# Squares between powers on GpSimd, weight casts over both passes, the gate bias in the sum, slots traded, last rows shared

**Trace summary.** The page is one execution under the profiler, slowest core; times in us unless marked ns, Lnnn a source line. Parts: engine busy times, 40 slices in busy tenths (PEclk is TensorE's granted clock), DMA queues, the critical chain, the costliest instruction groups (busy, mean ns, idle before and its releaser), DMA issues.

```text
span 1554.2 us, 21059 instructions; the slowest of 8 cores (1536.9 to 1554.2 us)
## 1 busy us (share of the span) xinstructions
PE 1384.0 (89%) x6630; PEld 652.4 (42%) x6630; DVE 770.1 (50%) x1300; ACT 574.1 (37%) x900; POOL 340.8 (22%) x307
## 2 busy tenths in 40 slices
PE   5786978999999969979989998997997998999896
PEld 1333534555556424434433443443443443344342
DVE  5234517523555435356366356454545636635645
ACT  0343424437677444234225114314423422511430
POOL 0111104105666122032032022012203203202201
PEclk9798998999999979989999998998998999999898
DMA  9998998585654534553562473355454356247332
GB/s 299 239 193 185 199 201 161 149 175 134 152 135 118 179 119 158 195 190 135 185 248 98 147 261 145 137 201 189 151 190 190 136 185 249 97 147 258 149 137 108
DMA packets 111260, 268.99 MB, mean 173 GB/s; under 512 B 5808, under 2 KB 73776, under 8 KB 93744
## 3 DMA queue, kind: packets, MB, share of 16 engines
q1 hardware_dynamic: 77616, 242.47, 45.0%
q0 software_dynamic: 16640, 16.78, 9.4%
q10 hardware_dynamic: 16896, 8.39, 1.9%
HBM read 248.75 MB, written 50.33 MB: 192 GB/s over the span
## 4 chain that ended last, share of the span: by engine, by line
PE 60%; DVE 10%; DMA 9%; issue 6%; POOL 6%; ACT 5%; SPq 2%; DVEq 0%; POOLq 0%; ACTq 0%
PE ps L291 32%; PE ps L298 7%; PE ps L444 6%; PE ps L397 6%; PE ps L327 5%; DMA sb_gw_f<-w_in 4%; POOL sb_S L1003 4%; DMA sb_gt_f<-b_gate_bc 2%; PE ps L407 2%; DVE sb_S L795 2%; ACT sb_sq L559 2%; DMA scr_a<-sb_aTs 2%; DVE sb_xf L813 1%; PE ps L283 1%; SPq L1021 1%
## 5 line engine op out<-in xcount | busy, mean ns | idle before, releaser
L291 PE MATMUL ps<-sb_hT,sb_wb 128*128 128x512 bf16 x2560 | 604.2, 392 | 63.4 <-ACT sb_sg L570 59.3
L291 PEld LDWEIGHTS ps<-sb_hT,sb_wb 128*128 128x128 bf16 x2560 | 256.5, 101 | 389.8 <-issue 107.9
L913 POOL TENSOR_TENSOR sb_small<-sb_small 128x1 f32<-128x1 f32 x96 | 75.5, 787 | 867.4 <-DVE sb_small L622 763.2
L291 PE MATMUL ps<-sb_hT,sb_gluw 128*128 128x512 bf16 x1024 | 235.2, 389 | 17.4 <-DVE sb_gateb L677 10.0
L291 PEld LDWEIGHTS ps<-sb_hT,sb_gluw 128*128 128x128 bf16 x1024 | 102.2, 100 | 140.6 <-issue 32.1
L785 DVE TENSOR_TENSOR sb_s<-sb_s,sb_sg 128x512 bf16<-128x512 bf16 x128 | 56.9, 466 | 178.8 <-ACT sb_sg L570 135.6
L1008 POOL TENSOR_TENSOR sb_t32a<-sb_ys,sb_meanB 128x512 f32<-128x512 bf16 x64 | 79.7, 1256 | 218.9 <-DVE sb_rstdB L867 191.6
L444 PE MATMUL ps<-sb_s,sb_wb 128*128 128x512 bf16 x512 | 120.9, 379 | 0.0
L298 PE MATMUL ps<-sb_ys,sb_wb 128*128 128x512 bf16 x512 | 120.9, 379 | 0.0
L397 PE MATMUL ps<-sb_wb,sb_hT 128*128 128x512 bf16 x512 | 120.9, 379 | 0.0
L896 DVE TENSOR_TENSOR sb_mbt<-ps,sb_sg 128x512 bf16<-128x512 f32 x64 | 44.3, 692 | 142.9 <-PE ps L298 142.9
(11 more groups left out here) (96 smaller groups left out, 1369.5 us busy)
## 6 DMA issues: line engine op xcount, KB each, us to landing
sb_wb<-scr_w SPq DMA_DIRECT2D x128, 1024.0 KB, 6.4
sb_xn<-x SPq DMA_DIRECT2D x32, 512.0 KB, 19.5
sb_xf<-x SPq DMA_DIRECT2D x32, 512.0 KB, 8.0
out<-sb_xf SPq DMA_DIRECT2D x32, 512.0 KB, 3.6
scr_w<-w_in POOLq DMA_DIRECT2D x10, 1024.0 KB, 32.3
sb_ada<-w_ada SPq DMA_DIRECT2D x8, 1024.0 KB, 20.5
sb_gw_f<-w_in SPq DMA_DIRECT2D x4, 2048.0 KB, 41.2
scr_a<-sb_aTs SPq DMA_DIRECT2D x16, 512.0 KB, 16.5
```

What stands on the lines that cost most here:

```text
L291: last = pe.matmul(b[:, :], w[:, kc, (n % 4) * 128:(n % 4) * 128 + 128], h_strip(i, kc), start=(kc == 0), stop=(kc == 7))
L913: pool.tensor_tensor(out=rstd1[k][:, :], in0=tmp1[k][:, :], in1=neghalf[:, 0:1], op=ALU.pow).then_inc(sem["pool_rstd"], 1)
```

**Timings so far.**

| what | value |
|---|---|
| median of 3 runs | 1556.53 us (1553.6 to 1558.72) |
| profiled execution | 1555.98 us; span of its slowest core (core 3) 1554.2 us |
| spans of the eight cores | 1536.9 to 1554.2 us |
| TensorE busy | 1384.0 us, 89%, 6630 matmuls |
| VectorE, ScalarE, GpSimd busy | 770.1, 574.1, 340.8 us |
| granted TensorE clock, slowest core | 0.950 of full |
| copies | 268.99 MB, mean 173 GB/s; casting copies 16.78 MB, 9.4% of the DMA engines' time |
| chain that ended last | PE 60%, DVE 10%, DMA 9%, issue 6%, POOL 6%, ACT 5% |

**Reference program.**

```python
shift, scale, gate = split(c @ w_ada + b_ada)
h = rmsnorm(x, g_pre) * (1 + scale) + shift
val, glu, zA, u, v, zB, gA, gB = split(h @ w_in)           # eight pieces of 1024 columns
a  = val * sigmoid(glu)
yA = silu(layernorm(causal_conv31(a) + conv_b)) * silu(zA) @ w_conv_out
s  = tril(w_s) mixed over 128 positions of layernorm(gelu(v)), + b_s
yB = (gelu(u) * s * silu(zB)) @ w_sgu_out
x  = x + gate * ((sigmoid(gA) * yA + sigmoid(gB) * yB) @ w_o)
out = rmsnorm(x, g_final)
```

**Patch.**

- GpSimd, second pass: for strips after the first, two adds, a power, two adds, a power, two adds, a power, an add, a power, in place of four powers and seven adds. ScalarE: `squares_at` gives the place of each square: strip 0 two after zb 6, then one each after zb 7 and u 0 to u 4; other strips five after zb 3 and one each after zb 4, 5, 6. In strip 0 the statistics stand behind u 7, `high_parts` behind u 6 and `split_sums` behind u 7.
- Casts: one a strip from strip 2 on and one a group in the conv pass, in place of two a strip in strips 1 to 4, one a strip in 5 to 7 and one in each of the first three groups. v's two pieces are issued at strips 5 and 6 in place of strip 0, the first taps built at strip 2 in place of 4.
- SP: `load_x(2)` stands right behind the GLU weights; the first taps are loaded at strip 1; the gate bias comes as row 0 of a zero matrix, loaded into `gateb` early, and the first step of the gate's sum adds it.
- Slots: piece n lies in slot (0, 2, 3, 1)[n % 4]; the first uses of slots 1 and 3 change their waits with it.
- Tail: VectorE makes the four residuals, then finishes rows 2 and 3; ScalarE scales rows 0 and 1 and GpSimd multiplies them by g_final.

```diff
+SLOT = [(0, 2, 3, 1)[n % 4] for n in range(len(STREAM))]
...
+def squares_at(i, place):
+    if i == 0:
+        return {6: (0, 1), 7: (2,), 8: (3,), 9: (4,), 10: (5,), 11: (6,), 12: (7,)}.get(place, ())
+    return {3: (0, 1, 2, 3, 4), 4: (5,), 5: (6,), 6: (7,)}.get(place, ())
...
-        o += [("u", i, j) for j in range(7)]
-        o += [("stat", i, 0), ("stat", i, 1), ("u", i, 7)]
+        n = 8 if i == 0 else 7
+        o += [("u", i, j) for j in range(n)] + [("stat", i, 0), ("stat", i, 1)] + [("u", i, j) for j in range(n, 8)]
...
-            def squares(i):
-                on.wait_ge("ld_y", 16 * (i + 1))
-                for j in range(8):
-                    if j >= 2:
-                        on.wait_ge("pool_s2", 7 * i + j - 1 if j > 2 else 7 * i + 1)
-                    elif i > 0:
+            def squares(i, place):
+                for j in squares_at(i, place):
+                    on.wait_ge("ld_y", 16 * (i + 1))
+                    if j > 2:
+                        on.wait_ge("pool_s2", 7 * i + j - 2)
+                    if i > 0:
                         on.wait_ge("dve_lnmul", 8 * i)
...
-                    if j == 3:
-                        squares(i)
+                    squares(i, j)
...
-                    if j == 4:
+                    squares(i, 8 + j)
+                    if j == (6 if i == 0 else 4):
                         high_parts(i)
...
+            for u in range(2):
+                on.wait_ge("pool_rstd", 4 * NT + 32 + 4 * (NT - 1) + u + 1)
+                act.activation(out=xf_[u][:, :], in_=xf_[u][:, :], func=AF.Copy,
+                               scale=rstd1[u]).then_inc(sem["act_fin"], 1)
...
                     if kc == 0:
-                        dve.tensor_scalar(out=gateb[:, sl], in0=gt_f[0][:, sl], scalar1=col(C_C, 0), scalar2=None,
-                                          op0=ALU.mult).then_inc(sem["dve_gacc"], 1)
+                        on.wait_ge("ld_bgate", 16)
+                        dve.scalar_tensor_tensor(out=gateb[:, sl], in0=gt_f[0][:, sl], scalar=col(C_C, 0),
+                                                 in1=gateb[:, sl], op0=ALU.mult,
+                                                 op1=ALU.add).then_inc(sem["dve_gacc"], 1)
...
             def gate_rows():
-                on.wait_ge("ld_bgate", 16)
...
-                    dve.tensor_tensor(out=gateb[:, sl], in0=bank("mod", 0, 3 + half)[:, :], in1=gt_f[0][:, sl],
-                                      op=ALU.add).then_inc(sem["dve_gate"], 1)
+                    dve.tensor_copy(out=gateb[:, sl], in_=bank("mod", 0, 3 + half)[:, :]
+                                    ).then_inc(sem["dve_gate"], 1)
...
-                    if j == 5:
+                    if j == (7 if i == 0 else 5):
                         split_sums(i)
...
-            out_rows_of(NT - 1)
+            residual(NT - 1, 0)
+            residual(NT - 1, 1)
+            rank2 = residual(NT - 1, 2)
+            rank3 = residual(NT - 1, 3)
+            finish_rows(NT - 1, 2, rank2)
+            finish_rows(NT - 1, 3, rank3)
...
-                if i == 0:
-                    on.wait_ge("pool_cast", 4)
-                    for half in range(2):
-                        pool.dma_start(out=vw[half].ap(), in_=win_piece("v", half)
-                                       ).then_inc(sem["ld_w%d" % half], 16)
-                elif i < 5:
-                    cast()
-                    on.wait_ge("pe_val", 8 * i + 2)
-                    cast()
-                if i == 4:
+                if i == 2:
                     for m in range(4):
                         build_taps(m)
-                if i >= 5:
+                if i in (5, 6):
+                    pool.dma_start(out=vw[i - 5].ap(), in_=win_piece("v", i - 5)
+                                   ).then_inc(sem["ld_w%d" % (i - 5)], 16)
+                if i >= 2:
                     cast()
...
-                if g < 3:
-                    cast()
+                cast()
             for i in range(NT):
-                if i > 0:
-                    for u in range(4):
-                        rstd(u, 5)
                 for j in range(1, 8):
+                    if i > 0 and j in (3, 5, 7):
+                        rstd((j - 3) // 2, 5)
                     on.wait_ge("act_sq", 8 * i + j + 1)
...
+                if i > 0:
+                    rstd(3, 5)
...
+                if u < 2:
+                    on.wait_ge("act_fin", u + 1)
+                    pool.tensor_tensor(out=xf_[u][:, :], in0=xf_[u][:, :], in1=gfin[:, :],
+                                       op=ALU.mult).then_inc(sem["pool_fin"], 1)
...
                 if n == 0:
                     on.wait_ge("pe_mix", 56)
-                elif n == 1:
+                elif n == 3:
                     on.wait_ge("act_vn", 32)
-                elif n < 4:
+                elif n < 3:
                     on.wait_ge("pe_v", 64)
...
+            for u in range(4):
+                load_x(2, u)
             on.wait_ge("dve_cast", 4)
...
             load_gt(1)
+            sp.dma_start(out=gateb.ap(), in_=bgate_d).then_inc(sem["ld_bgate"], 16)
...
-                elif i == 3:
-                    on.wait_ge("dve_gacc", 14)
-                    sp.dma_start(out=gt_f[0].ap(), in_=bgate_d).then_inc(sem["ld_bgate"], 16)
-                    load_taps(0)
-                    load_taps(1)
```

More of the change, by code:

```diff
@@ L26 @@
         "act_xn", "act_vn", "act_hT", "act_sg", "act_v", "act_conv", "act_zb", "act_u", "act_sq", "act_hi", "act_sqrt",
-        "act_za", "act_ysilu", "act_gb", "act_ga",
+        "act_za", "act_ysilu", "act_gb", "act_ga", "act_fin", "pool_fin",
         "dve_init", "dve_ada", "dve_mod", "dve_hT", "dve_stat", "dve_xn", "dve_aT", "dve_wsm", "dve_cb",
@@ L135, in build_nc @@
     wada_d = dt_in("w_ada", [D, 3 * D])
-    bgate_d = dt_in("b_gate_bc", [128, D])
+    bgate_d = dt_in("b_gate_row", [128, D])
     win_d = dt_in("w_in", [D, 8 * D])
@@ L307, in piece @@
                 n = STREAM_AT[(i, name, half)]
-                on.wait_ge("ld_wb%d" % (n % 4), 16 * (n // 4 + 1))
-                return wb[n % 4]
+                on.wait_ge("ld_wb%d" % SLOT[n], 16 * (n // 4 + 1))
+                return wb[SLOT[n]]
             def mix(g, h):
@@ L425, in tensor_program @@
                     in_proj("zb", i, j, w)
-                for j in range(7):
+                before = 8 if i == 0 else 7
+                for j in range(before):
                     in_proj("u", i, j, piece(i, "u", j // 4))
@@ L434, in tensor_program @@
                               stop=True).then_inc(sem["pe_stat"], 1)
-                in_proj("u", i, 7, piece(i, "u", 1))
+                for j in range(before, 8):
+                    in_proj("u", i, j, piece(i, "u", 1))
                 for j in range(8):
@@ L548, in high_parts @@
                     act.activation(out=hilo[2 * k][:, :], in_=src[:, :], func=AF.Copy).then_inc(sem["act_hi"], 1)
[L550 to L555 removed]
+            def squares(i, place):
[4 more added lines that the diff above has]
+                    if i > 0:
                         on.wait_ge("dve_lnmul", 8 * i)
[L557 removed]
+                    else:
                         on.wait_ge("dve_mix", 64)
@@ L1086, in load_piece @@
                     on.wait_ge("cast%d" % k, 16)
-                sp.dma_start(out=wb[n % 4].ap(), in_=scr_w[k]).then_inc(sem["ld_wb%d" % (n % 4)], 16)
+                sp.dma_start(out=wb[SLOT[n]].ap(), in_=scr_w[k]).then_inc(sem["ld_wb%d" % SLOT[n]], 16)
             def load_y(i):
@@ L1109, in store_out @@
             def store_out(i, u):
-                on.wait_ge("dve_fin", 4 * i + u + 1)
+                if i < NT - 1:
+                    on.wait_ge("dve_fin", 4 * i + u + 1)
+                elif u < 2:
+                    on.wait_ge("pool_fin", u + 1)
+                else:
+                    on.wait_ge("dve_fin", 4 * i + u - 1)
                 sp.dma_start(out=rows_of(out_rows, i, u), in_=xf_[u].ap()).then_inc(sem["st_xf%d" % u], 16)
@@ L1136, in sync_program @@
             for i in range(NT):
-                if i + 2 < NT:
+                if 0 < i < NT - 2:
                     for u in range(4):
                         load_x(i + 2, u)
+                if i == 1:
+                    load_taps(0)
+                    load_taps(1)
                 if i == 3:
@@ L1146, in sync_program @@
                     load_gt(2 * i + 3)
-                elif i == 3:
-                    on.wait_ge("dve_gacc", 14)
-                    sp.dma_start(out=gt_f[0].ap(), in_=bgate_d).then_inc(sem["ld_bgate"], 16)
-                    load_taps(0)
-                    load_taps(1)
-                else:
+                elif i > 3:
                     for kc in range(2 * i - 8, 2 * i - 6):
@@ L1252 @@
     bs_bc = np.broadcast_to(inputs["b_sgu"][0][:, local].reshape(1, 1024), (128, 1024))
-    bgate_bc = np.broadcast_to(inputs["b_ada"][0][2 * D:].reshape(1, D), (128, D))
+    bgate_row = np.zeros((128, D), np.float32)
```

(3 more changed lines are left out.)

1 line of the change is left out of this document (removed).

**Estimate beforehand.** TensorE's waits, chiefly 59.3 us of input projections on ScalarE's Silu of zb and three waits in the first pass, were taken as the bound; 80 + 13.5 + 30 - 4 + 2.6 = 122 off 1556 gave 1434 us, range 1412 to 1466.

**After the run.** Change in run time: -6.1%.

The changed kernel takes 1460.59 us (median of four runs, 1455.08 to 1475.10) beside 1557.62 before: a ratio of 0.939, interval 0.932 to 0.947. The forecast was 1434, range 1412 to 1466. In some runs of some kernels the cores of a die have a lower granted clock for much of the time and the run is longer; medians and ratios here leave such runs out. The profile is of the longest of the four runs; its spans go from 1437.4 to 1473.5 us. Its two longest cores, 6 and 7, had less clock in the first pass than the rest, so I read the rows on core 3 (1450.5), as before, and take times of stages as medians over the eight cores.

What follows compares the result with a forecast made beforehand.

Steps and rivals of the forecast that it cites:

- strip 0: Strip 0 of the second pass: traded slots and new order of squares and statistics gain 13.5 us, bounds 11 to 16.
- the conv pass: Conv pass: eight casts where three stood lose 4 us, bounds 0 to 9.
- the last rows: Tail: two finishes of 1.28 us leave VectorE's last chain, gaining 2.6 us, bounds 1.3 to 3.
- the strips: Strips 1 to 7 of the second pass: reordered squares and powers gain 11.4 us each, 80 in all, bounds 64 to 88.
- the first pass: First pass: three TensorE waits and the slow clock behind them go, gaining about 30 us, bounds 24 to 34.
- T: Strips 1 to 7: time when VectorE's output rows end, forecast at 926.7 in the strip read, one microsecond either way.
- the 0.9 for the clock: Strips 1 to 7: half of the 1.9 us a strip that u7 and the statistics gain if full clock holds.
- The upper bound of 88: Strips 1 to 7: largest gain in us over seven strips, from 10.7 plus 1.9 for the clock in each.
- Table loads: Rival, strip 0: five squares between Gelus each cost two loads of 1.28 us, 12.8 us longer, 1447; chance 0.07.
- over 10 us of idle: Sign for the first pass: the forecast is wrong if it still shows this much idle.
- the slower rival: Conv pass: casts starve the loads of R so each of eight groups waits, 1561 us or more; chance 0.02.
- The normalisation: Rival, strips 1 to 7: TensorE waits at gb4 of the conv branch for what it saved, 1514 us; chance 0.05.

Runs made afterwards that it cites:

- e4: Changed kernel with all eight squares in one run behind zb3 in strips 1 to 7, powers still between the adds; 1453.5 us (one run).
- e5: Changed kernel with GpSimd's four powers ahead of the adds again, squares still spread over zb3 to zb6; 1519.6 us (one run).
- e9: Kernel before with one number changed: each square waits for the add two before it, not the one just before; 1535.3 us.
- e8: Changed kernel with the casts' schedule undone: two in strips 1 to 4, one in 5 to 7, three in the conv pass; 1465.0 us.
- e3: Kernel before plus only the new order of squares and powers, with their wait, and strip 0's order; old copies, slots, last rows; 1474.1 us.
- e1: Changed kernel with the last of the fourteen casts held until strip 0's ys has landed; 1458.8 us.
- e6: Changed kernel with mean squared plus variance (L633) as a tensor_scalar with one tensor and two scalars; 1459.5 us.
- e12: Changed kernel with first-pass copies earlier, last cast behind ys, squares in one run, one-input L633, and statistics behind u7 in every strip; 1432.8 us.

**Why the prediction was right, and where not.**

The total lies in the range, 27 us above the forecast. Three of the five terms lie outside their own bounds: strip 0 gained 2.3 for 11 to 16, the conv pass lost 9.1 for 0 to 9, the last rows gained 0.3 for 1.3 to 3. What holds the total is the strips, 82 of the 102 us, and the first pass.

- **Strips 1 to 7: right in size, incomplete in cause.** 11.7 us for 11.4, no wait for the Silu, statistics 0.84 and 1.76 for 0.6 and 1.8, and T where it was reckoned. I reckoned from the rows of the output, so the size did not depend on who carried it. In the parts, u7 came 11.4 us earlier for 10.5, and what lies behind u7 gained 0.3, so most of the 0.9 for the clock did not come. The upper bound of 88 takes 10.7 where the bound given for u7 is 11.7; with that it is 95. But "five squares after zb3 and one each after zb4, zb5 and zb6" carries little alone and costs 1.4 us beside the powers (e4, e5), and the shorter wait of the squares, worth 3.4 us a strip (e9), is not in the working. A cost was left out as well: L633 beside the adds, 1.30 for 0.22.
- **Strip 0: the step that failed.** "The last cast now runs beside it ... so I leave it there, with 2.5 us either way": ys came 6.5 us later on core 3, since the store of ys, which stands before the load that I looked at, took 17.0 us. The two pieces that were "out of its way" stood in the way of that store (e8, e3), and e1 shows the cast as the cause of the delay. The other term is "1.26 + 0.60 + 0.63 + 1.28 + 6.15 + 1.2 = 11.1", which measured 14.8: the durations were those of operations without a busy GpSimd beside them. The two make 10.2 us, the whole miss up to za. The wait of 3.02 us for a weight piece went, but on core 3 one of 1.4 us for an earlier piece came.
- **Table loads: the rival falls.** Gelu's line has eight table loads as before, one a strip; behind a strip's first Gelu none stands between a Square and a Gelu. The rule of the Trainium skill, "ScalarE: Activation LUTs", section "Table sets: the hidden batching unit", that I held against this part has no hold here: by the trace the two functions follow each other without a load.
- **First pass: 26 for 30, inside its bounds.** The three waits went. Taken word for word, the sign "over 10 us of idle" was met all the same: TensorE still waits 19.0 us for w_ada, 7.6 for h and 6.8 for the GLU weights, which it did before too (17.3, 8.9 and 6.3). What I missed is that the copies' new places have a price.
- **Conv pass: mis-sized.** -9.1 for -4 in this profile and -13 to -19 in five kernels with the same copies, where 9 was the bound. I priced the loads of R in a group's middle ("it has half a group, some 10.4 us") and not the first, which follows a store that runs beside two casts: the first of eight groups, cut where ScalarE takes the first v of the next, took 25.7 us for 21.2 (medians; 28.0 to 29.4 in the five). That is half of the loss here. The rest lies in the groups with casts, together 4.6 us in this profile, where 4 was the price. No group waited long enough to make it the slower rival.
- **Last rows: mis-sized.** 0.3 for 2.6; e6 names the 2.0 us.
- **The normalisation took nothing.** e12 moved the statistics behind u7 and still gained 1.1 us a strip.

**What to carry to other kernels.**

Work that is moved off one engine's queue has to be priced on what it runs beside at its new place: here the casts cost at R and ys nearly what their leaving the first pass saved. When two engines hand buffers to each other, check which use of a buffer each wait really protects; one index too strict cost 24 us. And on a chain of small VectorE operations, look at each one's inputs before putting GpSimd work beside it.

**What the runs showed of the hardware.**

- A VectorE operation of one number per partition with two inputs from SBUF took up to 1.33 us beside a GpSimd add or product, 0.22 without, and 0.27 beside it when it had one tensor and two scalars (e6). The Trainium skill, "SBUF — State Buffer", section "Who interferes with whom", says that a VectorE instruction with two SBUF inputs contends with a GpSimd instruction that reads SBUF, and that one with at most one, outside the 2-port modes, does not; the trace agrees.
- A store of 256 KB to scr_y took 17.0 us beside three loads of 1 MB and a casting copy (changed kernel, core 3), 13.2 and 8.1 beside three such loads alone (e1, e8) and 2.3 alone (e3). ScalarE, which waits for these stores' two buffers, waited 18.3 us for them in the conv pass of e4 and 5.1 in the kernel before (core 3, 350 to 520 us).
- Two of the four cores of a die ran from 100 to 250 us at a granted clock of 0.81, neither of the two levels (0.5 and 1) of all other stretches in the two profiles, while core 4 of the same die had 1.00. The Trainium skill, "TensorE: Matmul & The Clock Gate", section "Seeing it yourself", tells of a limiter that takes a whole die to 13/16 under dense matmuls; the value agrees, but here it was not the whole die. What set it off stays open.
